# The last query tile and half of the first output tile of the memory attention, issued in pieces between its units

## The edit

Tile memq7 (the last half of the last head's queries) is no longer computed ahead of the attention. Its 24 matmuls are issued in four pieces of 6 after units 3 to 6 of the attention; DVE takes it after unit 7, ACT rounds memo1's weights after unit 8 (before, both were done ahead of the attention). The first four of memo0's eight steps are issued in pieces of 3 matmuls after units 11 to 14; the other four follow the attention. Both tiles are in PSUM bank 4, which was the fourth score bank; the scores now use three banks in turn, and `attend_pe` issues two units' scores ahead instead of three. `attend_dve` and the other steps are unchanged. The banks of memo1 and all later tiles move on by one.

```diff
--- before.py
+++ after.py
@@ -552,9 +552,10 @@
         for m in range(8):
             plan(f"mx{m}", "dve")
         for m in range(8):
-            plan(f"memq{m}", "dve", f"mem_q{m // 2}", m % 2 == 1)
+            plan(f"memq{m}", "dve", f"mem_q{m // 2}", m % 2 == 1, in_bank=4 if m == 7 else None)
+        use_banks(0, 1, 2, 3)
         for m in range(8):
-            plan(f"memo{m}", "dve")
+            plan(f"memo{m}", "dve", in_bank=4 if m == 0 else None)
         for i in range(11):
             plan(f"g2_{2 * i}", "dve")
             plan(f"g2_{2 * i + 1}", "dve", f"g2_{i}", True)
@@ -1057,7 +1058,7 @@
         N_ALL = len(units)
         B1_SCORE_BANK = (0, 1)
         GQA_SCORE_BANK = (2, 3)
-        MEM_SCORE_BANK = (0, 1, 2, 4)
+        MEM_SCORE_BANK = (0, 1, 2)
         TRANS_BANK = (3, 6)
         GQA_TRANS_BANK = (4, 6)
         OUT_BANK = (5, 7)
@@ -1065,11 +1066,24 @@
         def score_bank(u):
 
             if units[u][0] == "mem":
-                return bank[MEM_SCORE_BANK[u % 4]]
+                return bank[MEM_SCORE_BANK[u % 3]]
             return bank[(GQA_SCORE_BANK if units[u][0] == "gqa" else B1_SCORE_BANK)[u % 2]]
 
         def trans_bank(u):
+
             return bank[(GQA_TRANS_BANK if units[u][0] == "gqa" else TRANS_BANK)[u % 2]]
+
+        MEM_FILL = 3
+
+        def mem_fill(u):
+
+            n = u - N_GQA - MEM_FILL
+            if 0 <= n < 4:
+                return "memq7", (2 * n, 2 * n + 1)
+            n = u - N_GQA - 11
+            if 0 <= n < 4:
+                return "memo0", (n,)
+            return None
 
         GQA_TILES = [*(f"z{g}" for g in range(1, 8)), *(f"v{i}" for i in range(4)), *(f"g{h}" for h in range(4))]
 
@@ -1114,7 +1128,9 @@
                 if qt == 0 and h % 2 == 0:
                     eng.wait_ge(rope2, 2 + h // 2)
             elif kind == "mem":
-                eng.wait_ge(exp_out, u - 3)
+                eng.wait_ge(exp_out, u - 2)
+                if h == 3 and qt == 0:
+                    taken(eng, "memq7")
             elif u >= 2:
                 eng.wait_ge(exp_out, u - 1)
             b = score_bank(u)
@@ -2387,16 +2403,24 @@
                     rec_branch(m, k)
             for m in range(8):
                 features(f"mx{m}", parts="g" if m == 0 else None)
-            for m in range(8):
+            for m in range(7):
                 features(f"memq{m}", big="mem" if m == 0 else None)
                 if m == 0:
                     big_total(eng, "mem")
-            taken(eng, "memq7")
+            taken(eng, "memq6")
             eng.wait_ge(mem_back, 32)
-            attend_pe(eng, N_GQA, N_ALL)
+
+            def fill_unit(eng, u):
+
+                if mem_fill(u):
+                    name, ks = mem_fill(u)
+                    features(name, parts="o" if name == "memo0" else None, ks=ks)
+
+            attend_pe(eng, N_GQA, N_ALL, ahead_by=2, between=fill_unit)
             eng.wait_ge(head_out, 18)
-            for m in range(8):
-                features(f"memo{m}", parts="o" if m == 0 else None)
+            features("memo0", parts="o", ks=range(4, 8))
+            for m in range(1, 8):
+                features(f"memo{m}")
             for i in range(11):
                 for n in ("g2_", "u2_"):
                     for j in range(2):
@@ -2751,9 +2775,15 @@
                 eng.wait_ge(merged, k + 1)
                 part_round(eng, f"g{k}")
             big_norm_behind("mem", "mx", "memq0")
-            for m in range(8):
+            for m in range(7):
                 filled(eng, f"memq{m}")
                 ahead(eng, f"memq{m}")
+
+            def round_after_fill(eng, u):
+
+                if u == N_GQA + MEM_FILL + 5:
+                    filled(eng, "memq7")
+                    ahead(eng, "memq7")
 
             def pair_end_mem(eng, u):
                 _, h, qt = units[u]
@@ -2763,7 +2793,7 @@
                     for i in range(2):
                         part_round(eng, f"o{2 * h + i}")
 
-            attend_act(eng, N_GQA, N_ALL, pair_end_mem)
+            attend_act(eng, N_GQA, N_ALL, pair_end_mem, round_after_fill)
             big_norm_behind("ffn2", "memo", "g2_0")
             nc.scalar.preload_act_table_set("silu_and_others")
             eng.wait_ge(pads, 1)
@@ -3253,14 +3283,20 @@
                     part_rest(eng, f"g{m - 1}")
             part_rest(eng, "g7")
             add_and_split("mem", "mx")
-            for m in range(8):
+            def take_query(m):
+
                 b = filled(eng, f"memq{m}")
                 eng.wait_ge(big_rb, big_at["mem"] + 1)
                 dve.tensor_tensor(ar(MEMQ + m), b[:, :], rb[:, 0:S], ALU.mult).then_inc(taken_dve, 1)
                 low_ahead(eng, f"memq{m}")
 
+            for m in range(7):
+                take_query(m)
+
             def rests_of_head(eng, u):
 
+                if u == N_GQA + MEM_FILL + 4:
+                    take_query(7)
                 _, h, qt = units[u]
                 if h and qt == TT - 2:
                     for i in range(2):
```

## The program it belongs to

```python
def memory_cross_attention(n, mem_n, w_q, w_kv, w_o):
    q = (n @ w_q).reshape(B, S, MEM_HEADS, MEM_HEAD_DIM)
    k, v = jnp.split(mem_n @ w_kv, 2, axis=-1)
    ...
    s = jnp.einsum('bshd,bmhd->bhsm', q, k).astype(jnp.float32) * (MEM_HEAD_DIM ** -0.5)
    p = jax.nn.softmax(s, axis=-1).astype(v.dtype)
    o = jnp.einsum('bhsm,bmhd->bshd', p, v).reshape(B, S, D_MODEL)
    return o @ w_o

n = rms_norm_2(h, norm_mem[l])
h = h + memory_cross_attention(n, mem_n, w_mem_q[l], w_mem_kv[l], w_mem_o[l])
```

## Baseline

| | us |
|---|---|
| median of three runs | 1755.09 (1752.66 to 1759.49) |
| the profiled execution, its own time | 1753.14 |
| span of its trace | 1751.3 |
| TensorE busy in the span | 1698.9 (97%) |
| VectorE busy | 936.3 (53%) |
| ScalarE busy | 694.5 (40%) |
| from the end of memq7's matmuls to the first matmul of memo0 | 1289.9 to 1331.4 |

### Profiler output for the unedited kernel

How to read it: one execution, slowest core, us unless ns; L and a number is a source line. 1 busy time by engine, 2 the same in 40 slices (tenths; PEclk the granted TensorE clock), 3 DMA queues, 4 the chain that set the end, 5 groups by cost and what they waited for, 6 DMA issues and landing times.

```text
span 1751.3 us, 20222 instructions
## 1 busy us (share of the span) xinstructions
PE 1698.9 (97%) x7819; PEld 1339.3 (76%) x7819; DVE 936.3 (53%) x1629; ACT 694.5 (40%) x1211; POOL 219.7 (13%) x172
## 2 busy tenths in 40 slices
PE   7989999999999999999999999999999999999998
PEld 5557778667888878887788777766887888887887
DVE  4456476443563333337655778865454655556334
ACT  3233344653423232234464656652333422223224
POOL 3243100002000000003000245531101100000000
PEclk9999999999999999999999999999999999999998
DMA  7243301213333322232221111124220233322221
GB/s 192 81 136 97 97 25 49 79 62 113 109 97 98 101 87 98 98 115 72 85 73 49 37 61 61 61 73 144 97 73 25 96 96 97 96 97 98 95 96 49
DMA packets 122368, 151.60 MB, mean 87 GB/s; under 512 B 8827, under 2 KB 110609, under 8 KB 121890
## 3 DMA queue, kind: packets, MB, share of 16 engines
q1 hardware_dynamic: 119986, 140.19, 25.2%
q0 software_dynamic: 2288, 10.12, 1.7%
HBM read 144.31 MB, written 6.00 MB: 86 GB/s over the span
## 4 chain that ended last, share of the span: by engine, by line
PE 88%; DVE 6%; issue 2%; ACT 2%; POOL 1%; DMA 1%; DVEq 0%; ACTq 0%; POOLq 0%
PE bank L1997 49%; PE bank L2031 16%; PE bank L1261 2%; PE bank L2253 2%; PE bank L2373 2%; PE bank L2250 1%; PE bank L1212 1%; PE bank L2345 1%; PE bank L774 1%; PE bank L1695 1%; PE bank L1124 1%; PE bank L1129 1%; PE bank L2128 1%; PE bank L1241 1%; PE bank L2056 1%
## 5 line engine op out<-in xcount | busy, mean ns | idle before, releaser
L1997 PE MATMUL bank<-act_high,w_high 128*128 128x512 f32 x1360 | 548.9, 404 | 8.9 <-DVE act_low L965 2.7
L1997 PE MATMUL bank<-act_high,w_low 128*128 128x512 f32 x1360 | 531.2, 391 | 0.0
L1997 PE MATMUL bank<-act_low,w_high 128*128 128x512 f32 x1360 | 530.6, 390 | 0.0
L643 ACT ACTIVATE w_high<-ring 128x1024 fp32r<-128x1024 f32 x222 | 234.4, 1057 | 673.2 <-PE bank L1997 458.4
L667 DVE TENSOR_TENSOR w_low<-ring,w_high 128x1024 fp32r<-128x1024 f32 x202 | 254.5, 1261 | 220.5 <-ACT w_high L643 220.5
L1997 PEld LDWEIGHTS bank<-act_high,w_high 128*128 128x128 f32 x1360 | 256.0, 188 | 71.9 <-issue 15.0
L1997 PEld LDWEIGHTS bank<-act_high,w_low 128*128 128x128 f32 x1360 | 255.7, 188 | 54.9
L1997 PEld LDWEIGHTS bank<-act_low,w_high 128*128 128x128 f32 x1360 | 256.2, 188 | 53.5 <-issue 4.4
L2031 PE MATMUL bank<-act_high,w_high 128*128 128x512 f32 x416 | 162.1, 390 | 2.4 <-DVE arena L3304 1.2
L2031 PE MATMUL bank<-act_low,w_high 128*128 128x512 f32 x416 | 161.9, 389 | 0.0
L2031 PE MATMUL bank<-act_high,w_low 128*128 128x512 f32 x416 | 161.9, 389 | 0.0
(11 more groups left out here) (372 smaller groups left out, 2154.2 us busy)
## 6 DMA issues: line engine op xcount, KB each, us to landing
ring<-in_ffn_w SPq DMA_DIRECT2D x32, 1024.0 KB, 5.4
ring<-in_w_in SPq DMA_DIRECT2D x28, 1024.0 KB, 5.4
ring<-in_w_up SPq DMA_DIRECT2D x22, 1024.0 KB, 5.1
ring<-in_w_down SPq DMA_DIRECT2D x11, 1024.0 KB, 5.1
ring<-in_w_mem_kv SPq DMA_DIRECT2D x8, 1024.0 KB, 5.5
ring<-in_cmp_w SPq DMA_DIRECT2D x4, 1024.0 KB, 7.8
ring<-in_w_out SPq DMA_DIRECT2D x4, 1024.0 KB, 5.9
ring<-in_w_mix_out SPq DMA_DIRECT2D x4, 1024.0 KB, 5.4
```

The source lines that it names most:

```text
L643: nc.scalar.activation(part(w_high, name), raw_part(name), ACT.Copy).then_inc(w_rounded, 1)
L1997: last = nc.tensor.matmul(b[0:rows, :], w[:, k, 0:rows], a, start=k == 0 and n == 0, stop=k == KT - 1 and n == 2)
```

## Measured

Change in run time: +0.87%.

The change is slower: 1768.35 us in the median of five runs (1767.69 to 1775.24) against 1755.09 before, a ratio of 1.0087 with a 95% interval of 1.0070 to 1.0104. By the medians that is 13.3 us, by the ratio 15.3 (12.3 to 18.3); the forecast was 1767, by a sum of +13.2.

The account below looks back on a forecast made before the run. PE bounds the kernel, its records filling 97% of the span. 0.87 + 17.3 + 1.6 + 0.4 - 7.0 = +13.2 us on the profiled 1753.14 gives 1766.3, stated as 1767 for the median; own range 1762 to 1773, wider range 1758 to 1779.

Parts of the forecast that it names:

- The term that decides: Attention: transposes wait 1.33 us for DVE's maximum, scaling and normalisation behind each set of scores, 13 times, +17.3 us.
- Up to the first transposes nothing changes.: From the tile's end to the first transposes: 4.97 us as before, following memq6 instead of memq7.
- the +0.87: Before the first transposes PE does three units' scores instead of four; the fourth's 0.87 us come later.
- Two units ahead: 13 waits of 1.33.: With the scores of units 3 to 15, PE waits 1.33 us for DVE before the transposes: +17.3 us.
- the pieces lie in no wait: Pieces stand behind the values, ahead of the wait's beginning, so their 8.16 us of work stay in the sum.
- Starting again, 0.12 a unit.: After each idle, transposes and values take longer: 13 x 0.12 = +1.6 us, with ends 0.6 and 2.9.
- What goes, 7.0.: Waits at the ends of heads, idles after unit 13 and the low clock behind them vanish: -7.0 us.
- DVE's work after units 7 and 14.: DVE's memq7 taking and memo1 split after unit 7 are covered; head 2's low parts after unit 14 cost +0.4.
- the +0.4 at unit 15: Head 2's low parts on DVE delay unit 15's normalisation: +0.3 us, with the restart there +0.4.
- The clock rival.: In the attention stage, waits lower PE's clock: 1784 us if half the work is affected, 1802 if all; chance 0.13.
- Another stage by more than 2 us.: Sign of being wrong: a stage other than the attention moves by more than 2 us.

Follow-up runs that it names:

- The two repairs: The changed kernel, but DVE normalises unit u + 1 ahead of the maximum of u + 2 (1749.24 us), or PE again issues three units ahead (1750.84 us).
- the seven kernels below the change in the table: The seven follow-up kernels, each an edit of the changed kernel; ratios to the kernel before from 0.9977 to 1.0100.
- DVE first, three ahead: The changed kernel with DVE normalising u + 1 ahead of the maximum of u + 2 and PE three units ahead; 1749.82 us, ratio 0.9977 to before.
- the kernel without pieces: The changed kernel with memq7 whole ahead of the attention and memo0 whole behind it; 1770.0 us, ratio 1.0100 to before.
- the reciprocal first: The changed kernel, but DVE takes the reciprocal of unit u's sum ahead of the maximum of u + 2; 1764.97 us, ratio 1.0062 to before.
- the piece in the wait: The changed kernel with each piece between the scores of u + 2 and the transposes of u; 1759.88 us, ratio 1.0048 to before.
- DVE first: The changed kernel, but DVE normalises unit u + 1 ahead of the maximum of u + 2; 1749.24 us, ratio 0.9992 to before.

## Looking back

### Why the prediction was right

The term that decides, a wait of the transposes for DVE's chain behind every set of scores, came in the place, from the releaser and in the size that were forecast; the other terms follow.

*Up to the first transposes nothing changes.* From the tile's end to the first transposes are 1289.53 to 1294.50 = 4.97 us, as in the earlier trace rows; the +0.87 for one set of scores fewer follows.

*Two units ahead: 13 waits of 1.33.* 2.19 or 2.20 less 0.87 are 1.32 or 1.33, in every unit. The forecast rested on a single instance of the chain before, at the first transposes, and on two rows of DVE that had been idle; since DVE idles ahead of every maximum now, the bare length is what comes each time. That the pieces lie in no wait is shown by their removal and, more sharply, by moving them.

*Starting again, 0.12 a unit.* Units without pieces after the change start their scores like this:

```profile
1325.75 1.03 PE L1149 MATMUL bank<-arena 128*128 128x256 f32 x4
...
1329.27 1.03 PE L1149 MATMUL bank<-arena 128*128 128x256 f32 x4
...
1332.63 1.03 PE L1149 MATMUL bank<-arena 128*128 128x256 f32 x4
```

Steps of 3.52 and 3.36 us alternate: 3.44 a unit, less 1.98 and 1.33: 0.13. In the four units with a piece of memq7 (1303.07 to 1322.39, 4.83 each, of which 1.36 are the piece) it is 0.16. Over 13 units that is about 1.9, so the term was some 0.3 us too small.

*What goes, 7.0.* All of it went: no wait of the values for ACT is left after the change. The two repairs show that the loss of 7.0 can be had only in part without the waits (4.1 and 3.1).

*DVE's work after units 7 and 14.* The first is covered, as forecast; the +0.4 at unit 15 did not come: the transposes of units 14 and 15 have no idle. Unit 14's product has no maximum ahead of it, and it ended at 1347.23, 1.26 us before unit 14's transposes began; with that lead the low parts of head 2 lay beside PE's work:

```profile
1346.88 0.35 DVE L1217 TENSOR_SCALAR sq<-sq,arena 128x256 f32<-128x256 f32 x1
...
1348.49 0.38 PE L1228 MATMUL bank<-const_sb,sq 128*128 128x128 f32 x2
```

*The clock rival.* It came once and small: 4.77 us from the transposes of unit 1 to those of unit 2 (1296.97 to 1301.74) instead of the 3.36 of units 9 to 10 at full clock, so +1.4, which my sum had not. With it the terms give 0.87 + 17.2 + 1.9 - 7.0 + 1.4 = 14.4; the stages differ by 14.5. The stretches of PE after the change (length, busy, granted clock, DMA):

```profile
1293.33:1296.97 3.64, 1.31 (x7) 0.94 0.00 0
1296.97:1300.40 3.43, 3.43 (x14) 0.57 0.00 0
1300.40:1345.00 44.60, 31.79 (x184) 1.00 0.08 25
```

The clock fell, to 1.2 GHz for most of 3.43 us, behind the emptiest stretch of the stage, where the first iteration has no values yet. Over the next 44.6 us, with a wait of 1.16 or 1.17 in every unit, it stayed full, at 2.4 GHz. The Trainium skill, page "TensorE: Matmul & The Clock Gate", section "A second HAM failure mode: psum-queue depth-cycling", tells of another kernel in which brief, frequent idles between groups of matmuls made the clock swing between half and full; in these 44.6 us it did not swing.

*The number.* The sum missed the stage by 1.3 us: 1.4 of clock and 0.3 of restarts that it had not, and the 0.4 that did not come. That the medians' 13.3 lies within 0.1 of the sum is chance; the stage says 14.5 and the ratio 15.3.

*Another stage by more than 2 us.* This sign of being wrong was met by the profiled pair, 5.0 us ahead of the stage, but not through the change: the seven kernels below the change in the table have the same code there and ended memq6 between 1283.28 and 1289.04, on both sides of 1284.52 before.

### What to carry to other kernels

How far ahead one engine issues is not a free number: it belongs to the order of the consumer's loop. In this kernel the consumer treated the newest input before it finished the older one, and the producer needed a whole step of other work between handing over the newest and asking for the older. That step could go only together with the consumer's order; the other order by itself did no harm ("DVE first, three ahead", stage 45.85). And work moved in to fill a wait is worth something only behind the instruction with which the wait begins: look at what stands directly ahead of the waiting instruction in its engine's order.

### What the runs showed of the hardware that was not expected

The clock does not fall each time behind a stretch equally empty. In the kernel without pieces the same two waits at the first units left PE's records covering 1.30 of 3.62 us, and it stayed full:

```profile
1298.28:1301.90 3.62, 1.30 (x7) 1.00 0.84 283
1301.90:1305.00 3.10, 2.20 (x14) 1.00 0.03 8
```

The kernels with the reciprocal first and with the piece in the wait fell in that place (granted 0.51 over 3.5 us and 0.53 over 3.6 us), as the change did. The DMA traffic differs too (283 GB/s here, none in the change); whether that matters was not tried. Unchanged code also differs between executions; the same instructions, before and then after the change:

```profile
200.34:209.47 9.13, 8.54 (x47) 1.00 0.35 116
```

```profile
203.49:214.16 10.67, 10.08 (x46) 0.84 0.31 99
```

That is 1.5 us; by the end of memq6 the two executions lie 5.0 us apart. So differences outside the stage are as large as the gain of the repairs in it (4.1 us with DVE first and 3.8 with three ahead as well, of which the ratios show 1.4 and 4.0); that they are the cause of that spread was not tried.
